# Trailing means of all channel groups on GpSimd, a tenth weight slot, and MLP evictions first

### What does this kernel compute?

```python
def _layer(x, p, conv_buf, pool_buf, pos0, w_in, ...):
    h = _rmsnorm(x, g_mix)
    z = h @ w_in                                   # 1024 -> 512 | 512 | 512
    a, gt, u = z[..., :D_CONV], z[..., D_CONV:2 * D_CONV], z[..., 2 * D_CONV:]
    c = a * jax.nn.sigmoid(gt)
    cv = depthwise_conv31(concat([conv_buf, c])) + conv_b
    cv = _layernorm(cv, ln_g, ln_b)
    cv = cv * jax.nn.sigmoid(cv)
    # four groups of 128 channels: trailing means over 2, 4, 8, 16 frames
    u_pad = jnp.concatenate([pool_buf, u], axis=1)
    for g, w in enumerate((2, 4, 8, 16)):
        s = csum[:, MAX_POOL:, g] - csum[:, MAX_POOL - w:MAX_POOL - w + L, g]
        means.append(s / jnp.minimum(w, pos + 1))
    d = pooled - u
    pm = jnp.einsum('blgc,gcd->blgd', d, pool_w) * pool_scale
    x = x + jnp.concatenate([cv, pm], axis=-1) @ w_out
    h2 = _rmsnorm(x, g_ffn)
    x = x + jnp.square(jax.nn.relu(h2 @ w_ff1)) @ w_ff2      # 1024 -> 4096 -> 1024
    gate = jax.nn.sigmoid(_rmsnorm(x, g_ple) @ w_gate)
    x = x + gate * (p @ w_ple)
    return x, new_conv, new_pool
```

### What does the change do?

Three things: `windows` runs the additions of all four groups on GpSimd, with one scratch pair (the other pair, 2 x 528 fp32 numbers per partition, is gone); the ring gets a tenth slot, and tA and tS may hold 6 units instead of 5; the two steps of `relu_evict` get priority -1 instead of 1, ahead of the norms' 0.

```diff
-CAP = (5, 4)
+CAP = (6, 4)
 UW = 2048
-NSLOT = 9
+NSLOT = 10
...
-        psA = sb("psA", [128, P, 66], F32); psB = sb("psB", [128, P, 66], F32)
         gsA = sb("gsA", [128, P, 66], F32); gsB = sb("gsB", [128, P, 66], F32)
-        pscr = Pool([(((psA, Buf()), (psB, Buf())), Buf())])
         gscr = Pool([(((gsA, Buf()), (gsB, Buf())), Buf())])
...
         def windows(t, g, ub, uB, uf, hok, info, wf, left):
...
-            E, scr = (POOL, gscr) if g == 3 else (DVE, pscr)
+            E, scr = POOL, gscr
             item = yield scr
...
         def relu_evict(t, m, bk, ok):
             T = t.T
-            yield act(t, lambda e: e.activation(out=t.hid[:, m, 0:T], in_=bk[0][:, 0:T], func=AF.Relu), [bk[1]], [t.hidB[m]], guard=t.convB)
+            yield act(t, lambda e: e.activation(out=t.hid[:, m, 0:T], in_=bk[0][:, 0:T], func=AF.Relu), [bk[1]], [t.hidB[m]], guard=t.convB, prio=-1)
             give(banks, bk)
             if DVE.t + 0.1 < ACT.t:
                 yield dve(t, lambda e: e.tensor_tensor(out=t.hid[:, m, 0:T], in0=t.hid[:, m, 0:T], in1=t.hid[:, m, 0:T], op=ALU.mult),
-                          [], [t.hidB[m]])
+                          [], [t.hidB[m]], prio=-1)
             else:
-                yield act(t, lambda e: e.activation(out=t.hid[:, m, 0:T], in_=t.hid[:, m, 0:T], func=AF.Square), [], [t.hidB[m]])
+                yield act(t, lambda e: e.activation(out=t.hid[:, m, 0:T], in_=t.hid[:, m, 0:T], func=AF.Square), [], [t.hidB[m]], prio=-1)
             put(ok)
```

### Where does the old version spend its time?

How to read it: one execution, slowest core, us unless ns; L and a number is a source line. 1 busy time by engine, 2 the same in 40 slices (tenths; PEclk the granted TensorE clock), 3 DMA queues, 4 the chain that set the end, 5 groups by cost and what they waited for, 6 DMA issues and landing times.

```text
span 6108.2 us, 106092 instructions; the slowest of 8 cores (6071.4 to 6108.2 us)
## 1 busy us (share of the span) xinstructions
PE 5743.2 (94%) x33615; PEld 2699.2 (44%) x33615; DVE 3070.8 (50%) x5184; ACT 2494.2 (41%) x4303; POOL 1107.6 (18%) x1280
## 2 busy tenths in 40 slices
PE   5799898899899999999999999999999999999998
PEld 2344444444444444444444444444444444444443
DVE  5454454455455555455545445544455455545454
ACT  4334434444344444344434434434344443444443
POOL 3222222222211111111112111111112111111111
PEclk9999999999999999999999999999999999999999
DMA  7887787877855546464555546455455645545453
GB/s 207 198 200 186 188 203 183 194 205 186 209 178 173 180 147 188 151 189 149 178 177 163 186 153 186 151 169 168 151 184 161 211 151 165 172 152 186 152 155 114
DMA packets 420124, 1068.33 MB, mean 175 GB/s; under 512 B 68752, under 2 KB 178960, under 8 KB 411408
## 3 DMA queue, kind: packets, MB, share of 16 engines
q1 hardware_dynamic: 344016, 849.58, 44.1%
q0 software_dynamic: 75584, 211.97, 16.8%
HBM read 989.29 MB, written 135.27 MB: 184 GB/s over the span
## 4 chain that ended last, share of the span: by engine, by line
PE 79%; DMA 10%; DVE 5%; issue 3%; SPq 2%; ACT 1%; POOL 0%; DVEq 0%; POOLq 0%; ACTq 0%
PE bank L525 79%; DMA ring<-wall 6%; SPq L186 2%; DVE psA L828 2%; DMA ring<-wbf 1%; DVE psB L828 1%; DMA tB_cv<-tB_pa 1%; DMA taps<-cw 0%; DVE tB_h L607 0%; DMA hstg<-cpl 0%; DVE tA_h L850 0%; ACT sq L591 0%; DMA tS_cv<-tS_h 0%; DMA tB_x<-xp 0%; DMA tA_c<-tA_cv 0%
## 5 line engine op out<-in xcount | busy, mean ns | idle before, releaser
L525 PE MATMUL bank<-tA_h,ring 128*128 128x512 bf16 x7680 | 1733.5, 380 | 36.5 <-DVE tA_h L607 28.2
L525 PE MATMUL bank<-tB_h,ring 128*128 128x512 bf16 x7680 | 1749.6, 382 | 4.3 <-DVE tB_h L607 2.9
L525 PEld LDWEIGHTS bank<-tA_h,ring 128*128 128x128 bf16 x7680 | 747.4, 98 | 944.1 <-issue 61.9
L525 PEld LDWEIGHTS bank<-tB_h,ring 128*128 128x128 bf16 x7680 | 750.8, 98 | 914.7 <-issue 42.7
L525 PE MATMUL bank<-tA_cv,ring 128*128 128x512 bf16 x4096 | 943.9, 385 | 18.1 <-DVE tA_cv L884 9.0
L525 PE MATMUL bank<-tB_cv,ring 128*128 128x512 bf16 x4096 | 931.5, 384 | 16.1 <-DMA ring<-wbf 15.9
L874 DVE TENSOR_TENSOR tA_x<-bank,tA_x 128x512 f32<-128x512 f32 x640 | 432.9, 688 | 538.2 <-PE bank L525 536.4
L874 DVE TENSOR_TENSOR tB_x<-bank,tB_x 128x512 f32<-128x512 f32 x640 | 434.1, 689 | 527.7 <-PE bank L525 525.2
L525 PEld LDWEIGHTS bank<-tA_cv,ring 128*128 128x128 bf16 x4096 | 402.7, 99 | 512.0 <-issue 51.0
L525 PEld LDWEIGHTS bank<-tB_cv,ring 128*128 128x128 bf16 x4096 | 402.8, 99 | 508.1 <-issue 41.6
L881 ACT ACTIVATE tA_cv<-bank 128x512 bf16<-128x512 f32 x512 | 301.8, 595 | 536.3 <-PE bank L525 536.2
(11 more groups left out here) (144 smaller groups left out, 4348.7 us busy)
## 6 DMA issues: line engine op xcount, KB each, us to landing
ring<-wbf SPq DMA_DIRECT2D x1288, 512.0 KB, 3.6
ring<-wall POOLq DMA_DIRECT2D x184, 512.0 KB, 7.9
wbf<-ring POOLq DMA_DIRECT2D x184, 512.0 KB, 8.2
Smat<-sbf SPq DMA_DIRECT2D x48, 1280.0 KB, 8.2
sbf<-Smat SPq DMA_DIRECT2D x16, 1280.0 KB, 9.5
tA_c<-tA_cv SPq DMA_DIRECT2D x128, 68.0 KB, 2.9
tB_c<-tB_cv SPq DMA_DIRECT2D x128, 68.0 KB, 3.0
tA_x<-xp SPq DMA_DIRECT2D x8, 1024.0 KB, 12.6
```

Of the source, the lines that this page charges most:

```text
L525: return [lambda e, q=q: e.matmul(q[0], lhsT=q[1], rhs=q[2], start=q[3], stop=q[4]) for q in pairs_of(bk)]
```

### How fast was the old version?

| | before |
|---|---|
| median of 3 runs | 6107.61 us (6092.45 to 6982.1) |
| profiled execution | 6109.27 us |
| its span, slowest core | 6108.2 us |
| TensorE (PE) busy | 5743.2 us, 94% |
| VectorE (DVE) busy | 3070.8 us, 50% |
| ScalarE (ACT) busy | 2494.2 us, 41% |
| GpSimd (POOL) busy | 1107.6 us, 18% |
| granted TensorE clock, mean over the cores | 0.981 to 0.985 of full speed |

### Faster or slower?

New time over old: 0.9882, so faster.

| | before | after |
|---|---|---|
| undisturbed executions | 6092.45 to 6108.87 us | 6030.74 to 6035.75 us |
| profiled execution | 6109.27 us | 6035.75 us |
| span of the slowest core | 6108.2 us | 6034.7 us |
| VectorE busy | 3070.8 us, 50% | 2892.5 us, 48% |
| GpSimd busy | 1107.6 us, 18% | 1381.1 us, 23% |

The ratio after to before is 0.9882, with a 95% interval of 0.9867 to 0.9897: about 72 us faster where 28 were forecast.

A forecast was written before the change was run, and what follows sets the result against it. TensorE was taken to bound the kernel, so only its 365 us of idle time could be won. The sum was about 6108 - 15 - 15 - 5 + 10, near 6080 us, with a range of 6015 to 6135.

The forecast's parts named there:

- the waits before the pool matmuls: TensorE's 66.7 us of waits there, mostly small order mistakes with ScalarE and VectorE, may shrink: minus 10 to 20 us.
- VectorE seldom ends a wait: VectorE, busy for half the span, loses 432 additions, some 217 us; the forecast sum gives this no term.
- The longer chain is off the path: Chain of means grows from about 6 to about 16 us plus handovers; at 2,132 us some 10 us of slack stay.
- The tenth slot: Tile A and the sample tile run six units ahead, cutting waits for fp32 and bf16 weights: minus 15 us.
- The priority of the MLP evictions: MLP evictions first act on about 33 us of waits for them: minus 5 us, partly given back by later norms.
- The additions in GpSimd's queue in the first pass: About 100 us of additions between weight loads, and a scratch pair shared by sample tile and tile A: plus 10 us.
- the way to slower: Additions stuck behind GpSimd's slot-waiting weight loads hold tiles A and B, some 15 us per first-pass layer: 6150 us.

### Why was the prediction right in direction and too small in size?

**The main cause of the outcome.** Before, VectorE's fp32 additions for the trailing means ran beside those of GpSimd for the group of 16 frames, and took twice their time: 1223 ns instead of 629 at 455 elements, 1220 instead of 559 at 384. So the subtractions that feed the pool matmuls (those that multiply by `pool_w`) came late, and TensorE, whose order is fixed when the program is built, waited 66.7 us before these matmuls in the whole kernel. All additions on GpSimd end this overlap; the waits fell to 6.1 us with this part alone. With that move alone the kernel took 6051 to 6060 us against 6100 to 6137, ratio 0.9909, most of the whole change's 0.9882; by the span of the median of the eight cores, averaged over a kernel's undisturbed executions ("the median core" below), it brought 50 us of some 77. That it is the overlap, and not the load on VectorE, is shown by two kernels which take nothing off VectorE: with the two engines kept from adding at the same time, by one scratch pair for both, the ratio was 0.9888 (0.9845 to 0.9930, from two executions), and with all additions on VectorE 0.9919 (0.9891 to 0.9946). The layer period (from an addition of tile A to the same one a layer later) was 350.30 us before and 346.19 to 347.47 us in all three. All three also have a single scratch pair and with it a new order of the queues; what these do by themselves was not run. A new order with the additions still slow did not help (below).

By the Trainium skill, page "SBUF — State Buffer", section "Who interferes with whom", a VectorE instruction with two SBUF inputs contends with a GpSimd instruction that reads SBUF. The trace agrees: these additions have two SBUF inputs each, and theirs is the doubling. The Trainium skill calls this contention an exclusive lock in the same section; whether one engine waits for the other's whole instruction no run here shows. GpSimd was slowed too, but less and not in every shape: its additions of 260 elements took 867 ns before and 745 after, those of 512 elements 1200 and 1039, those of 462 elements 1023 and 1035.

**The term that was mis-sized.** The forecast gave the waits before the pool matmuls 10 to 20 us of their 66.7, as "small order mistakes with ScalarE and VectorE". With the move alone 60.6 us of them went, and the kernel became some 50 us faster. The step that failed was to put these waits down to the order, and to the engine that the profile names. Of 65 such waits, 55 ended 0.35 to 0.37 us after VectorE's subtraction did; ScalarE had only happened to end close by. Nor was the order alone the cause: an order that removed the waits (0.8 us were left) while the additions stayed slow made the kernel slower, 6157 to 6181 us.

**"VectorE seldom ends a wait".** The forecast judged VectorE by its busy share (half the span) and by the same names, and counted the additions taken off it as worth nothing. (It gave them 217 us; their durations in the trace before add up to 260.6 us, and VectorE's busy time fell by 178.3.) As load they are worth nothing, as the two kernels that leave them there show; what counted was when they ran. The doubled duration stood in VectorE's timeline of the very layer that the forecast looks at (1.83 us for additions of 384 and 128 elements beside GpSimd, 0.96 us for 390 and 128 after it), and the forecast doesn't mention it.

**The longer chain is off the path.** Right, though its length was misread. The forecast lets the present chain end at 2139.5 us; that is GpSimd's last addition, and VectorE's last subtraction ended at 2143.13. From the first addition to the last subtraction the chain took 13.8 us in that layer and 25.5 in the same layer after the change (2115.26 to 2140.78), and the layer period fell all the same; tile B's work fills the time.

**The tenth slot.** The forecast was minus 15 us. Without it the kernel took 6047 to 6065 us instead of 6031 to 6036, 11 us by the spans of the profiled executions and 19 by the medians, ratios 0.9907 and 0.9882 with overlapping intervals, 13 us by the median core. The size is about right, but not by the way given: the waits for fp32 weights stayed (82.9 us before, 81.1 after), and those for bf16 weights fell from 22.5 to 5.9 us with nine slots too, by the move alone. What the slot brings seems to lie in the first pass (median of the cores 1890 us without it, 1879 with it; passes two to four 4128 and 4127), but there the cores of one execution differ by more than that.

**The priority of the MLP evictions.** A second term that was mis-sized. The forecast was minus 5 us; measured were some 15. Alone it gave 6093 and 6095 us against a middle of 6106, and 6074.0 against 6090.1 us by the median core; on top of the move the median core went from 6040.1 to 6026.4. The slowest core hides the second gain (ratios 0.9909 and 0.9907). Nor did it come by the way given. The forecast counted about 33 us of waits for the evictions, but of the 34.6 us that the trace has (22.2 on ScalarE, 12.4 on VectorE), 24.6 are waits before pool matmuls, already among the 66.7, and the priority alone left those at 64.9. What it shortened alone were the stretches from pass to pass (747.8 to 730.5 us for two). On top of the move it shortened waits most of which the move had brought: those for VectorE's squares of tile A's MLP and ScalarE's of the layer norm, 7.3 us in passes two to four before, were 45.8 us with the move and 16.5 with both.

**The additions in GpSimd's queue in the first pass.** Forecast plus 10 us, with 6150 us, 70 above the forecast, as the way to slower. (The 15 us per layer given for it make 60 us over four layers, or 120 if both tiles pay.) Neither came: the first pass took 1892.4 us before, 1884.5 with the move alone and 1893.1 with the whole change, and GpSimd's waits for a free slot fell from 534.3 to 483.0 us with the move alone and to 395.0 with the whole change.

**What stays open.** With the order of before recomputed for additions of twice the estimated cost, the waits before the pool matmuls fell to 0.8 us, yet the kernel was slower, ratio 1.0088, with a period of 357.18 us in one layer and 355.6 on average. So this way of scheduling the wait off, the one that was run, did not pay while the additions stayed slow; which of the moved waits makes the 5 to 7 us per layer was not isolated. Nor was it isolated why the stretches from pass to pass gain as much as the layer periods. Of the 74.1 us that the whole change took off passes two to four, nine layer periods of tile B make 33.5 and its two stretches from pass to pass 33.0; with the move alone it was 25.3 and 21.5 of 50.3. All kernels but that of the doubled cost gain 16.8 us or more in these two stretches, that with the priority alone too (17.3), so part of it may come with the order and not with the end of the overlap.

### What carries over to other kernels?

Before the work of two engines is called balanced, compare the durations of one shape where the other engine is at work and where it is not; a VectorE addition that takes twice as long beside GpSimd can cost more than an engine's load. Where a wait has several possible releasers, put the ends of all its inputs beside the start of the waiter: a constant distance (here 0.36 us) names the real one. Work on one engine after the other can beat work on both at once; here either engine would do. And before a small part of a change is called worthless, compare all cores: the slowest core showed nothing of the evictions' priority on top of the move (ratios 0.9909 and 0.9907) where the median core showed 14 us.

### What did the runs show of the hardware?

An fp32 addition of two SBUF tensors of 455 elements took VectorE 629 ns where GpSimd ran no such additions beside it and 1223 ns on average where it did, and GpSimd about 1033 ns where it ran them all. At 512 elements it was 692 ns on VectorE and 1054 ns on GpSimd where the two were kept apart. A bf16 product on VectorE, 0.42 us alone, took 1.04 us when it ran beside GpSimd's additions in the kernel with one scratch pair for both engines: the effect isn't limited to fp32.

```profile
2121.14 1.04 DVE L882 TENSOR_TENSOR tB_cv<-tB_cv 128x512 bf16<-128x512 bf16 x1 [0.38 <-ACT tB_cv L879]
...
2120.91 1.44 POOL L826 TENSOR_TENSOR gsA<-ub 128x462 f32<-128x462 f32 x2 [53.20 <-DVE tA_h L848]
```

That overlap remains in this kernel; its layer period was 0.6 us longer on average than with all additions on VectorE (347.4 and 346.8 us), and how much of this is the overlap was not isolated. The kernel with the whole change is not free of it either: 21 of the 128 subtractions on VectorE for tA and tB took 1.50 or 1.51 us there, where 0.69 us is usual.
